# An expert layer whose tokens are sorted on the chip by expert group, and run as 36 passes of 128 tokens behind four dense experts

## What was changed

The first four experts stay as they were, over all 256 tokens. For the rest, the kernel gives each token a rank by its group (counts by a triangular matmul, then ones), and builds a 0/1 matrix `place` that puts the tokens in that order; a float32 product with `place` sorts the tokens into two tiles of 128. Each tile is then taken through the eight experts of each group that can have tokens in it. Two tiles and four groups make five visits: the first tile with group 0, the second with group 3, and three between, whose group and tile are found on the chip and read by the DMA queue and by ScalarE as register values. The first visit has only experts 4 to 7, which makes 4 + 4 x 8 = 36 passes. In a pass the 128 sorted tokens are the stationary operand, the gate and up weights together are 256 moving columns, the hidden tile is turned by a transpose, and the down product goes into two PSUM banks. After each visit that sum is split in high and low parts and put back to the tokens' places by a 0/1 matmul into the four banks. The passes are written out one after the other, in place of the loop. The store and the loads of the token weights are gone.

In the first block the opening product is taken in the order in which its parts come (high parts first), four filler matmuls at the start become one, pieces of the weight splitting are moved between the steps of the selection and of the norms, and the norm's reciprocal square root is one ScalarE root with one Newton step instead of three Newton steps from a bit trick.

```diff

```

More of the change, by code:

```diff
@@ L42 @@
 E_N = 32
+DENSE, VISITS = 4, 5
+PASSES = [(0, j) for j in range(DENSE, 8)] + [(v, j) for v in range(1, VISITS) for j in range(8)]
+NV = len(PASSES)
 FF = 2816
@@ L105, in shape_constants @@
     put("flip", (p + j == P - 1).astype(np.float32))
[L106 to L109, removed]
+    put("iota", np.broadcast_to(np.arange(256), (P, 256)))
+    put("pcol", p)
     put("ones", np.ones((P, P), np.float32))
@@ L147 @@
 PLAN.phase("out", [True] * 8)
-PLAN.phase("moe", ffn_flags(E_N))
+PLAN.phase("moe", [True, True, False] + [True] * 10)
+PLAN.phase("visit", ffn_flags(NV))
 PLAN.phase("ffn0", ffn_flags(FT))
@@ L547, in _, with expert_pair @@
                 piece(PLAN.start["out"] + k, lambda s: raw[:, s, :], A["w_out"][0, k * P:(k + 1) * P, :])
-            feed_forward("moe", E_N)
+            M, V = PLAN.start["moe"], PLAN.start["visit"]
+            def expert_pair(at, e):
+                for z in range(2):
+                    piece(at + z, lambda s: slot_view(raw, s, KT, P), expert_cols(moe_w[z], e))
+            for e in range(DENSE):
+                expert_pair(M + (0, 3, 5, 7)[e], e)
+            for e in range(DENSE):
+                piece(M + 9 + e, lambda s: raw[:, s, :], expert_rows(e))
+            base = {0: 0, VISITS - 1: 3 * 8}
+            for i, (v, j) in enumerate(PASSES):
+                if v == 1 and j == 0:
+                    sp.wait_ge(*nth("ctl_ok", 1))
+                    for u in (1, 2, 3):
+                        base[u] = sp.value_load(ctl[0:1, u - 1:u], min_val=0, max_val=24)
+                expert_pair(V + 3 * i, base[v] + j)
+                if i:
+                    piece(pass_down(i - 1), lambda s: raw[:, s, :], expert_rows(base[PASSES[i - 1][0]] + PASSES[i - 1][1]))
+            piece(pass_down(NV - 1), lambda s: raw[:, s, :], expert_rows(base[VISITS - 1] + 7))
             feed_forward("ffn0", FT)
@@ L814, in down @@
                     m.then_inc(used, 1)
[L816 to L820, removed]
+                if LEAD[ph] == 3:
                     def one_up(i, bank):
@@ L896, in _, with opening @@
             norm_tile(0, 1)
-            keep_warm(4, 0, cols=P)
-            for t in range(NT):
[L899 to L907, removed]
+            keep_warm(1, 0, cols=P)
+            def opening(t, i, x, w, stop=False):
+                k0, kn = A_KS[i]
+                v = slot_view(w, i, kn, A_W)
+                for k in range(kn):
+                    m = pe.matmul(ps[:, t, 0:A_W], x[:, k0 + k, t * P:(t + 1) * P], v[:, k, :],
+                                  start=x is xT_hi and w is w_hi and k0 + k == 0, stop=stop and k0 + k == KT - 1)
+                return m
+            pe.wait_ge(norm_hi, 2)
+            for i in (0, 1):
+                pe.wait_ge(hi_done, i + 1)
+                opening(0, i, xT_hi, w_hi)
+            pe.wait_ge(xT_ready, 2)
+            for i in (0, 1):
+                opening(0, i, xT_lo, w_hi)
+            for i in (0, 1):
+                pe.wait_ge(lo_done, i + 1)
+                opening(0, i, xT_hi, w_lo)
+            pe.wait_ge(norm_hi, 4)
+            for i in (0, 1):
+                opening(1, i, xT_hi, w_hi)
+                opening(1, i, xT_hi, w_lo)
+            pe.wait_ge(hi_done, 3)
+            for t in range(NT):
+                opening(t, 2, xT_hi, w_hi)
+            opening(0, 2, xT_lo, w_hi)
+            pe.wait_ge(xT_ready, 4)
+            for i in (0, 1):
+                opening(1, i, xT_lo, w_hi).then_inc(used, 1)
+            opening(1, 2, xT_lo, w_hi)
+            pe.wait_ge(lo_done, 3)
+            opening(0, 2, xT_hi, w_lo, True)
+            opening(1, 2, xT_hi, w_lo, True).then_inc(used, 1)
             in_pieces(3, 4)
@@ L1186, in moe_begin, with count_products @@
                 pe.wait_ge(sig("comb01_ok"), 1)
+                dense_down(0)
+                dense_down(1)
+                sorted_x(0)
+                sorted_x(1)
+                dense_down(2)
+                dense_down(3)
+            def count_products():
+                pe.wait_ge(*nth("counted_ok", 1))
+                for t in range(NT):
+                    o = ps[:, 3, 128 + 4 * t:132 + 4 * t]
+                    pe.matmul(o, strict, counted[:, t, 0:4], start=True, stop=t == 0)
+                    if t:
+                        pe.matmul(o, C("ones"), counted[:, 0, 0:4], start=False, stop=True)
+                for t in range(NT):
+                    m = pe.matmul(ps[:, 3, 136:144], C("ones"), counted[:, t, :], start=t == 0, stop=t == 1)
+                m.then_inc(sig("counts_ps"), 1)
@@ new lines, in rank_products, with table_products @@
+            def rank_products():
+                pe.wait_ge(*nth("rank_diag", 1))
+                for t in range(NT):
+                    m = pe.matmul(ps[:, 3, T + t * P:T + (t + 1) * P], C("ones"), diag_rank[:, t, :], start=True, stop=True)
+                m.then_inc(sig("rank_ps"), 1)
+            def table_products():
+                pe.wait_ge(*nth("place_ok", 1))
+                pe.wait_ge(*nth("route_ok", 1))
+                pe.wait_ge(*nth("rank_row_ok", 1))
+                for tile in range(NT):
+                    for t in range(NT):
+                        m = pe.matmul(ps[:, 3, 160 + 13 * tile:173 + 13 * tile], place[:, t, tile * P:(tile + 1) * P],
+                                      route[:, t, 0:13], start=t == 0, stop=t == 1)
+                m.then_inc(sig("table_ps"), 1)
@@ new lines, in dense_down @@
+            def dense_down(e):
+                i = PLAN.start["moe"] + 9 + e
+                s = i % RING
+                pe.wait_ge(hid_ready, e + 1)
+                pe.wait_ge(lo_done, i + 1)
+                for t in range(NT):
+                    c = slice(t * P, (t + 1) * P)
+                    for h in range(2):
+                        r = slice(h * WID, (h + 1) * WID)
+                        m = mm3(ps[:, 2 * t + h, :], hid_hi[:, e % 2, c], hid_lo[:, e % 2, c], w_hi[:, s, r], w_lo[:, s, r],
+                                e == 0, False)
+                m.then_inc(used, 1)
@@ new lines, in sorted_x @@
+            def sorted_x(g):
+                pe.wait_ge(hid_mul, 3 + g)
+                for k in range(4 * g, 4 * g + 4):
+                    bank = (4, 6, 5, 7)[k // 2]
+                    for t in range(NT):
+                        v = x_res[:, t, :].rearrange("p (c k) -> p k c", k=KT)
+                        m = pe.matmul(ps[:, bank, (k % 2) * T:(k % 2 + 1) * T], v[:, k, :], place[:, t, :],
+                                      start=t == 0, stop=t == 1)
+                m.then_inc(sig("xs_ps"), 1)
@@ new lines, in pass_up @@
+            def pass_up(i):
+                v, par, at = PASSES[i][0], i % 2, PLAN.start["visit"] + 3 * i
+                s = at % RING
+                if i == 0:
+                    pe.wait_ge(sig("xs_ok"), 2)
+                elif opens(i) and v < VISITS - 1:
+                    pe.wait_ge(sig("xv_ok"), 2 * v)
+                x_hi, x_lo = {0: (xs_hi[:, 0], xs_lo[:, 0]), VISITS - 1: (xs_hi[:, 1], xs_lo[:, 1])}.get(
+                    v, (xv_hi[:, v % 2], xv_lo[:, v % 2]))
+                pe.wait_ge(lo_done, at + 2)
+                for k in range(KT):
+                    if i and k == 3:
+                        pass_transpose(i - 1)
+                    c = slice(k * P, (k + 1) * P)
+                    m = mm3(ps[:, 4 + par, 0:T].rearrange("p (z c) -> p z c", z=2), x_hi[:, k, :], x_lo[:, k, :],
+                            w_hi[:, s:s + 2, c], w_lo[:, s:s + 2, c], k == 0, k == KT - 1)
+                m.then_inc(used, 1 + PLAN.step(at + 1))
@@ new lines, in pass_transpose, with pass_down_products @@
+            def pass_transpose(i):
+                pe.wait_ge(hid_mul, DENSE + i + 1)
+                pe.transpose(ps[:, 4 + i % 2, T:T + P], hid[:, i % 2, 0:P], ident).then_inc(sig("hidT_ps"), 1)
+            def pass_down_products(i):
+                v, par, at = PASSES[i][0], i % 2, pass_down(i)
+                s = at % RING
+                first, last = opens(i), i == NV - 1 or opens(i + 1)
+                pe.wait_ge(hid_ready, DENSE + i + 1)
+                pe.wait_ge(lo_done, at + 1)
+                if first and v:
+                    pe.wait_ge(sig("yv_ok"), 2 * v)
+                for h in range(2):
+                    r = slice(h * WID, (h + 1) * WID)
+                    m = mm3(ps[:, 6 + h, :], hid_hi[:, par, 0:P], hid_lo[:, par, 0:P], w_hi[:, s, r], w_lo[:, s, r],
+                            first, last)
+                    if last and (h == 0 or i == NV - 1):
+                        m.then_inc(sig("yv_ps"), 1)
+                if i < NV - 1:
+                    m.then_inc(used, 1)
@@ new lines, in to_tokens @@
+            def to_tokens(v):
+                pe.wait_ge(sig("back_ok"), v + 1)
+                end = v == VISITS - 1
+                for t, h in ((0, 0), (0, 1), (1, 0), (1, 1)) if end else ((0, 0), (1, 0), (0, 1), (1, 1)):
```

(188 more changed lines are left out.)

298 lines of the change are left out of this document (174 added, 124 removed).

## The program it belongs to

```python
def hier_moe(h, w_rg, b_rg, w_re, b_re, w_gate, w_up, w_down):
    # 256 tokens, 4 groups of 8 experts, hidden width 128
    g_sel = jnp.argmax(g_logits, axis=-1)                     # one group for each token
    ...
    top_v, top_i = lax.top_k(e_in_group, EXPERT_TOPK)         # two of its eight experts
    top_w = jax.nn.softmax(top_v, axis=-1) * g_w
    ...
    for e in range(N_EXPERTS):
        hid = jax.nn.silu(xf @ w_gate[e]) * (xf @ w_up[e])
        y = y + combine[:, e:e + 1] * (hid @ w_down[e]).astype(f32)
```

## Where the time went without the edit

| | before |
|---|---|
| time, median of 3 runs | 1543.87 us (1543.37 to 1545.18) |
| the profiled execution: its time, its span | 1542.71 us, 1540.8 us |
| TensorE matmul busy | 1497.6 us (97%) |
| TensorE weight load busy | 1282.1 us (83%) |
| VectorE busy | 1201.1 us (78%) |
| ScalarE busy | 790.4 us (51%) |
| bytes moved, mean rate | 266.20 MB, 173 GB/s |
| the chain that ended last: TensorE, VectorE, ScalarE | 85%, 9%, 4% |

### One profiled run, no edit

One profiled execution on the slowest core, in us unless ns is written; L12 is line 12 of the kernel. 1 busy time (PEld: TensorE's weight loads), 2 busy tenths in 40 slices (PEclk: granted clock), 3 DMA queues, 4 the chain that ended last, 5 costly groups with the idle time before them and its releaser, 6 DMA issues.

```text
span 1540.8 us, 23595 instructions
## 1 busy us (share of the span) xinstructions
PE 1497.6 (97%) x8186; PEld 1282.1 (83%) x8186; DVE 1201.1 (78%) x2164; ACT 790.4 (51%) x1196; POOL 43.5 (3%) x68
## 2 busy tenths in 40 slices
PE   7989999999999999999999999999999999999998
PEld 6767789888888888887878888888888889888886
DVE  4876477988888888778688878785887786598886
ACT  6548554444444544446796434465444465554443
POOL 4100000000000300000000000000000000000000
PEclk9999999999999999999999999999999999999999
DMA  9635445755555676655244766644766643356661
GB/s 258 176 106 186 137 137 198 272 186 198 191 179 164 188 217 189 192 176 180 60 124 153 220 188 190 191 141 148 216 193 190 185 145 110 101 180 203 197 189 57
DMA packets 258540, 266.20 MB, mean 173 GB/s; under 512 B 10512, under 2 KB 210496, under 8 KB 258224
## 3 DMA queue, kind: packets, MB, share of 16 engines
q1 hardware_dynamic: 255040, 255.87, 54.7%
q0 software_dynamic: 3440, 9.54, 2.3%
HBM read 264.21 MB, written 1.09 MB: 172 GB/s over the span
## 4 chain that ended last, share of the span: by engine, by line
PE 85%; DVE 9%; ACT 4%; issue 2%; DMA 0%; DVEq 0%; SPq 0%; ACTq 0%
PE ps L747 22%; PE ps L661 13%; PE ps L749 13%; PE ps L663 13%; PE ps L662 13%; PE ps L750 3%; DVE w_lo L2046 2%; DVE xT_both L2090 1%; PE ps L1255 1%; ACT w_hi L1527 1%; PE ps L1416 1%; ACT sq L1652 0%; PE ps L691 0%; ACT xT_both L1536 0%; DVE arena L2333 0%
## 5 line engine op out<-in xcount | busy, mean ns | idle before, releaser
L1592 ACT ACTIVATE w_hi<-raw 128x1024 fp32r<-128x1024 f32 x276 | 290.8, 1058 | 159.3 <-PE ps L663 138.6
L2051 DVE TENSOR_TENSOR w_lo<-raw,w_hi 128x1024 fp32r<-128x1024 f32 x276 | 328.8, 1219 | 1.0
L747 PE MATMUL ps<-xT_both,w_hi 128*128 128x512 f32 x1218 | 306.6, 391 | 0.0
L2046 DVE TENSOR_TENSOR w_lo<-raw,w_hi 128x1024 fp32r<-128x1024 f32 (+4 forms) x209 | 247.1, 1210 | 42.3 <-ACT w_hi L1527 40.4
L747 PEld LDWEIGHTS ps<-xT_both,w_hi 128*128 128x128 f32 x1218 | 228.9, 188 | 45.9
L1587 ACT ACTIVATE hid_sil<-hid_sil 128x256 f32<-128x256 f32 x120 | 50.1, 418 | 360.1 <-DVE hid_sil L2116 318.9
L1527 ACT ACTIVATE w_hi<-raw 128x1024 fp32r<-128x1024 f32 (+4 forms) x209 | 210.9, 1048 | 29.6 <-PE ps L663 25.8
L749 PEld LDWEIGHTS ps<-xT_both,w_lo 128*128 128x128 f32 x1392 | 189.9, 190 | 13.6
L749 PE MATMUL ps<-xT_both,w_lo 128*128 128x256 f32 x1392 | 194.1, 282 | 0.0
L661 PE MATMUL ps<-w_hi,hid_hi 128*128 128x512 f32 x480 | 188.5, 393 | 0.8 <-DVE hid_lo L2163 0.7
L663 PE MATMUL ps<-w_hi,hid_lo 128*128 128x512 f32 x480 | 187.3, 390 | 0.0
(11 more groups left out here) (395 smaller groups left out, 2160.0 us busy)
## 6 DMA issues: line engine op xcount, KB each, us to landing
raw<-in_ffn_w_gate_dram SPq DMA_DIRECT2D x88, 512.0 KB, 4.2
raw<-in_ffn_w_up_dram SPq DMA_DIRECT2D x88, 512.0 KB, 5.3
raw<-in_ffn_w_down_dram SPq DMA_DIRECT2D x88, 512.0 KB, 4.1
raw<-in_w_in_dram SPq DMA_DIRECT2D x40, 512.0 KB, 4.9
raw<-in_w_gate_dram SPq DMA_DIRECT2D x32, 512.0 KB, 3.5
raw<-in_w_up_dram SPq DMA_DIRECT2D x32, 512.0 KB, 4.3
raw<-in_w_down_dram SPq DMA_DIRECT2D x32, 512.0 KB, 3.5
raw<-in_rg_w_in_dram SPq DMA_DIRECT2D x16, 512.0 KB, 4.7
```

The source lines that it names most:

```text
L747: pe.matmul(o, hi[:, k, :], both[:, :, k, :], start=k == 0, stop=False)
L1592: act.activation(w_hi[:, s, :], raw[:, s, :], ACT.Copy).then_inc(hi_done, 1)
L2046: dve.tensor_tensor(w_lo[0:parts, s, 0:cols], raw[0:parts, s, 0:cols], w_hi[0:parts, s, 0:cols].bitcast(F32), ALU.subtract).then_inc(lo_do ...
L2051: dve.tensor_tensor(w_lo[:, s, :], raw[:, s, :], w_hi[:, s, :].bitcast(F32), ALU.subtract)\
```

## Timing with the edit

New time over old: 0.9564, so faster.

The kernel took 1476.57 us (median of 4 runs, 1476.34 to 1477.04) against 1543.62 us before in the same comparison: a ratio of 0.9564 (95% interval 0.9549 to 0.9579), 67 us less. The profiled execution has a span of 1474.6 us, 66.2 us less than before.

A forecast was written before the change was run, and what follows sets the result against it. TensorE was taken to bound the expert layer, with VectorE and DMA level in the new passes. Passes 176, put-backs 5, sorting and down product 11, end 4: 196 us for 232; with 6 us from the opening and norms, 42 less, 1502 us (1480 to 1530).

The forecast's parts named there:

- The length of a pass: Expert layer: 4.9 us a pass, as three level resources wait for each other through a two-pass ring; 36 take 176 us.
- the gain of the first block: First 25 us, TensorE idle for 7.8 us: new opening order and shorter norm chains give back about 6 us in all.
- the put-backs: Expert layer: putting five visits back, 40 matmuls of 0.23 us partly inside the passes' waits, adds 5 us.
- the last visit's end: End of the expert layer: the serial end of the last visit adds 4 us.
- the sorting and the fourth down product: Expert layer: 32 float32 products with short waits, and the fourth dense down product, add 11 us together.
- the layer that was replaced: Old expert layer: 28 experts taken away at 8.30 us each, 232 us.
- The other two terms of a pass: Per pass: VectorE some 4.3 us; DMA 4.6 to 4.8 us for 1.57 MB at 326 to 340 GB/s.
- The level resources: In a pass: TensorE 4.4 us, VectorE some 4.3 us and transfers 4.6 to 4.8 us, said to wait for each other.
- The strongest way to a slower time: Passes: DMA sustains only some 245 GB/s, a pass takes 6.4 us, whole near 1552 us; slower overall had chance 0.07.

## Looking back

### Why the prediction was wrong

The direction was right, and so was the source of the gain, less work for TensorE in the expert layer. The length of a pass and the gain of the first block were not: 42 us less were forecast (1502 us, 1480 to 1530), 67 us were measured (1476.57 us).

**The main cause of the gain: TensorE has less to do in the expert layer, and it stays full.** Sorting lets each pass hold 128 tokens and one group's expert, so that 28 experts at 8.30 us become 36 passes at 4.37 us. The expert layer took 277.52 us before and 227.13 us after, 50.4 of the 66.2 us by which the span fell. That a pass is TensorE's own sum was tried from three sides. With 0.96 us of matmuls more in each pass the kernel took 32.4 us more, of 34.6 us that were added; with half of the bytes in each pass it took 1476.42 us, the same as with all of them; with 0.96 us of matmuls less in each pass it gained only 11.2 us, as TensorE then waited for VectorE, and 3.6 us were the transfers' (with the bytes halved as well it gained 14.7 us).

**The step that failed first: the length of a pass.** The prediction called TensorE (4.4 us), VectorE (4.3 us) and the transfers (4.6 to 4.8 us) level, and put a pass at 4.9 us for their waiting for each other. A pass took 4.37 us, TensorE's term to 0.03 us, and the waits did not come: TensorE was busy in 24.98 to 25.00 of every 25 us of the passes while the DMA share was 0.93 to 0.98 and VectorE had 22 to 23 us. The 36 passes make 157 us where 176 were forecast. Some of that was lost again in the next term: the put-backs were costed at 5 us, as partly inside those waits, and without waits their 40 matmuls took the whole 9 us. Passes, put-backs and the last visit's end together took 172.7 us, where 185 were forecast; this is 12.3 us of the miss, with another 2 us in smaller terms (the sorting and the fourth down product took 10.2 us for 11, and the layer that was replaced was 1 us longer).

**The other two terms of a pass were too long.** VectorE's operations are shown longer than the distance of their starts, as the matmuls are: low parts shown with 1.22 us start 1.13 us apart, and where VectorE had no gap (no third up product, half of the bytes) a pass took it 3.89 us and not 4.3. For the transfers, the prediction divided a rate by its share (189 GB/s at 0.58, 303 at 0.89) to get 326 to 340 GB/s for full engines. The passes moved 326 to 349 GB/s at shares of 0.93 to 0.98, and the kernel with the third up product left out moved 380 GB/s in one stretch of 25 us at a share of 1.00, by which 1.57 MB would take 4.1 us (an estimate from that rate):

```profile
300.00:325.00 25.00, 22.00 (x140) 19.22 (x139) 24.64 (x34) 23.42 (x35) 0.00 (x0) 1.00 1.00 380
```

So the busy share of the DMA engines is not a scale on which the rate grows in proportion, and a share of 0.96 did not mean that anything waited: with the bytes halved the time stayed the same. The Trainium skill's page "DMA: Bandwidth & Descriptors", section "Where 436 GB/s comes from", gives about 358 GB/s as one core's part of the HBM rate (half of a stack's 716 GB/s) and lets it bind for transfers between HBM and SBUF; one core ran here and moved 380 GB/s, and the measurement decides.

**The level resources were near, but near is not slow.** VectorE and the transfers did stand close behind: without the third up product a third of the saved matmul time came through (11.2 of 34.6 us), and 14.7 us with half of the bytes as well. What stands next is VectorE, with 3.89 us of its own work for a pass and with the hidden tile's remainder behind the low parts of two pieces. No run moved the remainder in that order. The ring of six pieces holds two passes; that this depth is what kept the small delays from TensorE was not tried with another depth.

**The second step that failed: the first block.** 6 us were forecast from TensorE's 7.8 us of idle time in the first 25 us and from shorter norms; 15.85 us came. Only 3.24 us lie in the opening (a wait for ScalarE that both kernels have ended at 34.66 us before and at 31.42 us after). The larger part lay further on. Before, TensorE stood still four times between 60 and 112 us, 9.5 us in all (2.48, 1.49, 4.17 and 1.39 us), because the low parts of its next weight pieces came behind chains of VectorE operations: the token selection, the recurrent state and two norms; the longest wait stood behind the first of these norms. VectorE's timeline before, ahead of the end of that wait at 102.46 us:

```profile
97.26 0.17 DVE L2065 SCALAR_TENSOR_TENSOR small<-small 128x8 f32<-128x8 f32 x1
97.46 1.22 DVE L2413 TENSOR_TENSOR xn<-ps,small 128x1024 f32<-128x1024 f32 x1
98.72 1.23 DVE L2418 TENSOR_TENSOR xn<-xn,small 128x1024 f32<-128x1024 f32 x1
99.98 1.29 DVE L2422 TENSOR_TENSOR arena<-arena,xn 128x512 f32<-128x512 f32 x2
101.19 2.35 DVE L2046 TENSOR_TENSOR w_lo<-raw,w_hi 128x1024 fp32r<-128x1024 f32 x2
```

The change places those pieces between the steps of the chains, and one such wait of 0.7 us was left there. With only this order put back the kernel took 1487.21 us, 10.6 us more; by its trace 1.0 us of this lies in the opening, ahead of every piece that was moved, and about 9.7 us are the order's. The prediction did not look at what ended TensorE's idle time between 50 and 115 us, where one row of the waits names it. The shorter root alone was not tried; beside the opening and the order some 3 us remain, of which 1.4 us are a wait for the transposed attention output that no longer occurs, and no run shows how the rest divides.

**The strongest way to a slower time** was a DMA rate of 245 GB/s; the passes moved 326 to 349 GB/s. Its price of 1552 us left out most of the put-backs: with all of the prediction's terms (230 + 5 + 11 + 4 us for 232, less 6) it is 1556 us.

### What to carry to other kernels

Where several resources look level, work out each from the distance of starts or from a stretch in which it is really the limit, and ask what the longest alone would give before a share for friction is added. Here TensorE ran without a gap with the DMA engines at a share of 0.96 and VectorE at nine tenths. A rate divided by its share is no ceiling, and work that is to hide in waits must be paid if the waits do not come. Before a first block of many short chains is costed, read TensorE's waits by releaser: an engine that takes both the chains and the weights in program order makes the matmuls wait for the chains, and placing the weight work between the steps of the chains was worth about 9.7 us here, waits and slow matmuls together.

### What the runs showed of the hardware that was not expected

A wait of TensorE can cost more than its length. In the kernel before, after an idle time of 4.17 us, matmuls of 512 columns started 0.43 us apart and not 0.23 us:

```profile
102.46 0.80 PE L661 MATMUL ps<-w_hi,xT_both 128*128 128x512 f32 x1 [4.17 <-DVE w_lo L2046]
103.06 0.63 PE L662 MATMUL ps<-w_lo,xT_both 128*128 128x512 f32 x1
103.48 0.63 PE L663 MATMUL ps<-w_hi,xT_both 128*128 128x512 f32 x1
...
106.40 0.39 PE L662 MATMUL ps<-w_lo,xT_both 128*128 128x512 f32 x1
```

The mean granted clock from 102.4 to 106.4 us is 0.58, most of the stretch at the level of 1.2 GHz, and the slow matmuls cost 1.7 us beyond the wait. In the run with only the order put back, a wait of 3.10 us was followed by some 1.5 us of slow matmuls, which began 1.2 us after TensorE had gone on. The other waits for low parts between 60 and 112 us (2.48, 1.49 and 1.39 us in the kernel before; 1.49, 1.79 and 1.71 us in that run) had no slow stretch behind them, only a first matmul that was about 0.1 us longer. The Trainium skill's page "TensorE: Matmul & The Clock Gate", section "What's actually happening", says that the throttled clock is the default and that activity releases it; the traces here agree, with 0.43 us a matmul behind the wait of 4.17 us and 0.23 us when TensorE had been busy again.

In the changed kernel the granted clock is 1.00 in every 25 us of the first block. In its first 25 us this row does not tell all: matmuls on 312 columns start 0.26 us apart up to 10.9 us, and 0.14 us apart from there. How long the slow starts lasted differed by 3.6 us between executions with the same opening (up to 10.9 us and up to 14.5 us).
